# Dense pieces of the first two row tiles and of weight tile 0, row tile 1 in two transfers, low part of the rows last, eight warm-up products

### What is the reference?

```python
def reference(x, mem, g_norm, w_in, sinks, rel_bias, g_mem, w_mem_kv, w_out, g_final):
    hn = rms_norm(h, g_norm[layer])                 # h is x: 1024 x 2048
    proj = hn @ w_in[layer]
    (aq, ak, av, bq, bk, bv, iq, ik, iw, cq, gate) = jnp.split(proj, split_points, axis=-1)
    oa = sliding_window_sink_attention(...)
    ob = indexed_sparse_attention(...)              # top-256 keys of all 1024 rows: needs bk of all rows
    oc = memory_cross_attention(...)
    y = jnp.concatenate([oa, ob, oc], axis=-1) * jax.nn.silu(gate)
    h = h + y @ w_out[layer]
    return rms_norm(h, g_final)
```

### What does the change do?

Row tiles 0 and 1 and weight tile 0 are laid out in DRAM piece by piece, each piece contiguous. Row tile 1 comes in two transfers of 512 columns with a semaphore each. For tiles 0 (beyond its first quarter) and 1, TensorE waits for the rows' high part, does high x high and low x high for the four heads, and only then waits for the rows' low part. The warm-up products go from 11 to 8. The helper `x_parts(k)` counts the pieces of row tiles 0 to k.

```diff
--- before.py
+++ after.py
@@ -74,7 +74,7 @@
 XHALF = 2
 NPIECE = 2 * (NMEM // P)
 PIECE = D // 2
-WARM = 11
+WARM = 8
 
 
 
@@ -360,6 +360,7 @@
         self.fin_dve = sem("fin_dve")
         self.out_stored = sem("out_stored")
         self.x_first = [sem(f"x_first{i}") for i in range(2)]
+        self.x_second = sem("x_second")
         self.w_first = sem("w_first")
         self.w_high_first = sem("w_high_first")
         self.w_low_first = sem("w_low_first")
@@ -367,6 +368,21 @@
         self.w_loaded = [sem(f"w_loaded{i}") for i in range(NPLACE)]
         self.x_loaded = [sem(f"x_loaded{i}") for i in range(NX)]
         self.xn_loaded = sem("xn_loaded")
+
+
+def first_weights(w_stream, half):
+
+    n = P * XQ
+    return w_stream[n * half:n * half + n].rearrange("(p w) -> p w", p=P)
+
+
+def x_piece(xT, k, a, z):
+
+    at = P * (SEQ * k + a)
+    return xT[at:at + P * (z - a)].rearrange("(p w) -> p w", p=P)
+
+
+X_PIECES = [[(0, XQ), (XQ, 512), (512, SEQ)], [(0, 512), (512, SEQ)]]
 
 
 def hybrid_layer(nc, xT, x_first, x_own, memT, mem_rows, w_stream, sinks, rel_bias_t, g_final, mask_b, mask_a, out):
@@ -545,18 +561,19 @@
                 if k >= NX:
                     sp.wait_ge(s.x_low, x_parts(k - NX))
                     sp.wait_ge(s.xsq_done, k - NX + 1)
-                sp.dma_start(x_raw[:, k % NX, :], xT[k]).then_inc(s.x_loaded[k % NX], 16)
+                sp.dma_start(x_raw[:, k % NX, :], x_piece(xT, k, 0, SEQ)).then_inc(s.x_loaded[k % NX], 16)
 
 
             sp.dma_start(x_gained[:, 0:NGAIN + XQ], x_first).then_inc(s.x_first[0], 16)
-            w0 = w_stream[TILE_AT[0]:TILE_AT[1]].rearrange("(p w) -> p w", p=P)
-            sp.dma_start(raw_of(0, 256, 512), w0[:, 256:512]).then_inc(s.w_loaded[RAW_AT[0]], 16)
-            sp.dma_start(x_raw[:, 0, XQ:512], xT[0, :, XQ:512]).then_inc(s.x_first[1], 16)
-            sp.dma_start(x_raw[:, 0, 512:SEQ], xT[0, :, 512:SEQ]).then_inc(s.x_loaded[0], 16)
+            sp.dma_start(raw_of(0, 256, 512), first_weights(w_stream, 1)).then_inc(s.w_loaded[RAW_AT[0]], 16)
+            sp.dma_start(x_raw[:, 0, XQ:512], x_piece(xT, 0, XQ, 512)).then_inc(s.x_first[1], 16)
+            sp.dma_start(x_raw[:, 0, 512:SEQ], x_piece(xT, 0, 512, SEQ)).then_inc(s.x_loaded[0], 16)
             for k in range(KT):
                 if k == 1:
                     tile(k)
-                    x_tile(k)
+                    for f in range(2):
+                        cols = slice(512 * f, 512 * f + 512)
+                        sp.dma_start(x_raw[:, 1, cols], x_piece(xT, 1, cols.start, cols.stop)).then_inc((s.x_second, s.x_loaded[1])[f], 16)
                 if k > 1:
                     x_tile(k)
                     tile(k)
@@ -662,7 +679,10 @@
                 act.activation(hn_hi[:, 0, 0, cols], x_raw[:, 0, cols], ACT.Copy, scale=gT[:, 0:1]).then_inc(s.x_high, 1)
 
             def x_high_half(k, f):
-                act.wait_ge(s.x_loaded[k], 16)
+                if k == 1 and f == 0:
+                    act.wait_ge(s.x_second, 16)
+                else:
+                    act.wait_ge(s.x_loaded[k], 16)
                 act.activation(hn_hi[:, f, k, :], x_raw[:, k, 512 * f:512 * f + 512], ACT.Copy, scale=gT[:, k:k + 1]).then_inc(s.x_high, 1)
 
             def high(n):
@@ -719,8 +739,7 @@
                 act.wait_ge(s.h_ready, i + 1)
                 act.activation(fin_junk[:, a:z], h_res[:, a:z], ACT.Square, accum_out=fssq[:, i:i + 1]).then_inc(s.sq_out, 1)
 
-            w0 = w_stream[TILE_AT[0]:TILE_AT[1]].rearrange("(p w) -> p w", p=P)
-            act.dma_start(raw_of(0, 0, 256), w0[:, 0:256]).then_inc(s.w_first, 16)
+            act.dma_start(raw_of(0, 0, 256), first_weights(w_stream, 0)).then_inc(s.w_first, 16)
 
             act.wait_ge(s.ident_ready, 1)
             act.activation(warm[:, 0:1], ident[:, 0:1], ACT.Copy)
@@ -1411,13 +1430,24 @@
                         first_heads((0, 1), 0, lo, x_hi, False)
                         pe.wait_ge(s.w_low_dve, 1)
                         first_heads((2, 3), 0, lo, x_hi, False)
+                        pe.wait_ge(s.x_high, 2)
+                        first_heads(range(BH), 1, hi, x_hi, False)
+                        first_heads(range(BH), 1, lo, x_hi, False)
                         pe.wait_ge(s.x_low, 2)
-                        for h in range(BH):
-                            first_heads((h,), 1, hi, x_hi, False)
-                            first_heads((h,), 1, hi, x_lo, False)
-                            first_heads((h,), 1, lo, x_hi, False)
+                        first_heads(range(BH), 1, hi, x_lo, False)
                         continue
-                    pe.wait_ge(s.x_low, x_parts(k) - (fs == (0,)))
+                    if k < XHALF:
+
+                        f = fs[0]
+                        pe.wait_ge(s.x_high, x_parts(k) - (f == 0))
+                        for part, t in ((hi, hn_hi), (lo, hn_hi), (hi, hn_lo)):
+                            if t is hn_lo:
+                                pe.wait_ge(s.x_low, x_parts(k) - (f == 0))
+                            for h in range(BH):
+                                last = pe.matmul(bank[2 * h + f], part[:, P * h:P * h + P], t[:, f, k, :], start=k == 0 and part is hi and t is hn_hi,
+                                                 stop=False, skip_group_check=True)
+                        continue
+                    pe.wait_ge(s.x_low, x_parts(k))
                     for h in range(BH):
                         cols = slice(P * h, P * h + P)
                         last = three([bank[2 * h + f] for f in fs], hi[:, cols], lo[:, cols],
@@ -1792,6 +1822,8 @@
             t = wm[n - T_MV, :, 512:1024]
         else:
             t = np.concatenate([wo[m, :, c:c + 512] for m, c, _ in out_parts(n)], axis=1)
+        if n == 0:
+            t = np.stack([t[:, 0:XQ], t[:, XQ:2 * XQ]])
         tiles.append(np.ascontiguousarray(t).reshape(-1))
     return np.concatenate(tiles)
 
@@ -1815,7 +1847,7 @@
     def given(name, shape):
         return nc.dram_tensor(name, shape, F32, kind="ExternalInput").ap()
 
-    xT = given("x_turned", (KT, P, SEQ))
+    xT = given("x_turned", (KT * P * SEQ,))
     x_own = given("x_own", (P, D))
     memT = given("mem_turned", (4, P, 4, NMEM))
     mem_rows = given("mem_rows", (NMEM // P, P, D))
@@ -1852,7 +1884,8 @@
         rows = np.ascontiguousarray(blocks[order])
         b, a = masks(core)
         turned = np.ascontiguousarray(rows.reshape(SEQ, D).T.reshape(KT, P, SEQ))
-        in_maps.append({**common, "x_own": rows[OWN], "x_turned": turned,
+        pieces = [turned[k, :, a:z].reshape(-1) for k, cols in enumerate(X_PIECES) for a, z in cols]
+        in_maps.append({**common, "x_own": rows[OWN], "x_turned": np.concatenate(pieces + [turned[len(X_PIECES):].reshape(-1)]),
                         "x_first": np.ascontiguousarray(np.concatenate([gains, turned[0, :, 0:XQ]], axis=1)), "mask_b": b, "mask_a": a})
     nc = bacc.Bacc("TRN2", target_bir_lowering=False, num_devices=CORES, dynamic_dma_scratch_size=256)
     build_program(nc)
```

### What does the profiler show before the change?

How to read it: one execution, slowest core, us unless ns; L and a number is a source line. 1 busy time by engine, 2 the same in 40 slices (tenths; PEclk the granted TensorE clock), 3 DMA queues, 4 the chain that set the end, 5 groups by cost and what they waited for, 6 DMA issues and landing times.

```text
span 445.7 us, 6318 instructions; the slowest of 8 cores (442.9 to 445.7 us)
## 1 busy us (share of the span) xinstructions
PE 435.0 (98%) x2252; PEld 365.4 (82%) x2252; DVE 336.9 (76%) x617; ACT 273.0 (61%) x414; POOL 94.3 (21%) x51
## 2 busy tenths in 40 slices
PE   8999999999999999999999999999999999999992
PEld 8788888888888878888888888778899988888872
DVE  2597756364379999999999996567976565588994
ACT  4747738363377566666666577658763445577772
POOL 0000000003504656665565531021010000000000
PEclk9999999999999999999999999999999999999997
DMA  7579964534159999999999966986098527999903
GB/s 200 141 232 254 230 156 162 188 98 118 47 185 267 290 288 329 317 286 291 293 273 305 300 197 182 231 219 210 0 265 256 143 72 235 328 344 332 326 37 96
DMA packets 36923, 97.23 MB, mean 218 GB/s; under 512 B 4572, under 2 KB 7644, under 8 KB 36892
## 3 DMA queue, kind: packets, MB, share of 16 engines
q1 hardware_dynamic: 32924, 89.88, 65.2%
q10 hardware_dynamic: 3968, 6.95, 6.5%
HBM read 94.97 MB, written 1.58 MB: 217 GB/s over the span
## 4 chain that ended last, share of the span: by engine, by line
PE 77%; DVE 10%; DMA 4%; ACT 4%; issue 3%; POOL 1%; SPq 0%; ACTq 0%; DVEq 0%; POOLq 0%
PE bank L1381 21%; PE bank L1385 20%; PE bank L1383 20%; DVE w_lo L1012 5%; PE bank L1451 3%; PE bank L1542 2%; DMA x_gained<-x_turned 2%; PE bank L1595 2%; PE bank L1497 2%; PE bank L1498 2%; PE bank L1499 2%; DMA w_raw<-w_stream 1%; ACT w_hi L680 1%; DVE W L1139 1%; DVE memT_lo L1334 1%
## 5 line engine op out<-in xcount | busy, mean ns | idle before, releaser
L680 ACT ACTIVATE w_hi<-w_raw 128x512 fp32r<-128x512 f32 (+2 forms) x124 | 101.3, 822 | 55.8 <-PE bank L1385 33.6
L1012 DVE TENSOR_TENSOR w_lo<-w_raw,w_hi 128x512 fp32r<-128x512 f32 (+2 forms) x102 | 92.1, 914 | 37.0 <-ACT w_hi L680 36.7
L1381 PE MATMUL bank<-w_hi,hn_hi 128*128 128x512 f32 (+2 forms) x304 | 104.8, 379 | 0.2 <-POOL w_lo L622 0.2
L1385 PE MATMUL bank<-w_hi,hn_lo 128*128 128x512 f32 (+2 forms) x304 | 103.0, 373 | 0.0
L1383 PE MATMUL bank<-w_lo,hn_hi 128*128 128x512 f32 (+2 forms) x304 | 103.0, 373 | 0.0
L1381 PEld LDWEIGHTS bank<-w_hi,hn_hi 128*128 128x128 f32 x304 | 56.9, 188 | 11.4 <-POOL w_lo L622 0.9
L1385 PEld LDWEIGHTS bank<-w_hi,hn_lo 128*128 128x128 f32 x304 | 57.2, 188 | 10.3
L1383 PEld LDWEIGHTS bank<-w_lo,hn_hi 128*128 128x128 f32 x304 | 57.2, 188 | 9.8
L622 POOL TENSOR_TENSOR w_lo<-w_raw,w_hi 128x1024 fp32r<-128x1024 f32 (+1 forms) x22 | 51.9, 2360 | 60.8 <-DVE w_lo L1012 33.1
L1381 PE MATMUL bank<-hn_hi,w_hi 128*128 128x512 f32 x124 | 39.5, 392 | 0.3 <-DVE hn_lo L986 0.3
L1385 PE MATMUL bank<-hn_hi,w_lo 128*128 128x512 f32 x124 | 39.2, 390 | 0.0
(11 more groups left out here) (227 smaller groups left out, 725.4 us busy)
## 6 DMA issues: line engine op xcount, KB each, us to landing
w_raw<-w_stream SPq DMA_DIRECT2D x57, 512.0 KB, 6.0
w_raw<-w_stream SPq DMA_DIRECT2D x64, 256.0 KB, 5.0
x_gained<-x_turned SPq DMA_DIRECT2D x15, 512.0 KB, 6.9
w_raw_own<-w_stream SPq DMA_DIRECT2D x14, 512.0 KB, 6.2
w_raw_out<-w_stream SPq DMA_DIRECT2D x12, 512.0 KB, 6.8
w_raw_early<-w_stream SPq DMA_DIRECT2D x9, 512.0 KB, 6.9
w_raw_early<-w_stream SPq DMA_DIRECT2D x16, 256.0 KB, 6.8
w_raw_idx<-w_stream SPq DMA_DIRECT2D x5, 512.0 KB, 5.6
```

The lines of the kernel that those rows point to most:

```text
L680: act.activation(w_hi[:, n % NW, 0:w], raw, ACT.Copy).then_inc(s.w_high, 1)
L1012: dve.tensor_tensor(dst, raw, hi.bitcast(F32), ALU.subtract).then_inc(s.w_low_dve, 1)
L1381: pe.matmul(d, hi, r, start=start, stop=False, skip_group_check=mixed)
L1385: last = pe.matmul(d, lo, r, start=False, stop=stop, skip_group_check=mixed)
```

### What were the times without the change?

| what | value |
|---|---|
| median of 3 executions | 449.68 us (448.1 to 450.21) |
| profiled execution, its own time | 447.52 us |
| its span (slowest core; all cores 442.9 to 445.7) | 445.7 us |
| TensorE busy | 435.0 us, 98% of the span |
| VectorE busy | 336.9 us, 76% |
| ScalarE busy | 273.0 us, 61% |
| TensorE in the chain that ended last | 77% |
| VectorE / DMA / ScalarE in that chain | 10% / 4% / 4% |

### Did it help?

New time over old: 0.9972, so close to no change.

| | before | after |
|---|---|---|
| median of 20 executions | 450.07 us | 448.75 us |
| range of the 20 | 448.1 to 469.52 us | 447.29 to 450.45 us |
| ratio, 95% interval | | 0.9972, 0.9959 to 0.9985 |
| profiled execution, own time | 447.52 us | 448.71 us |
| span of its slowest core | 445.7 us | 446.9 us |

The kernel is faster by 0.28%, some 1.3 us. The profiled execution of before was faster than all 20 timed ones, so the two slowest spans cannot be subtracted; what follows goes by stages of all eight cores and by more traces.

A forecast was written before the change was run, and what follows sets the result against it. TensorE, 98% busy, was taken as the bound, its early start capped by tile 5's inputs. From 449.68 us, some 0.7 us gained gives 449.0 us; put at 448.6 us as the median may sit high, range 447.0 to 450.0 us.

The forecast's parts named there:

- The step that failed: Opening: TensorE starts tile 1 at about 11.9 us instead of 12.79 us, 0.9 us sooner; some 0.7 us should pass.
- high part first: Tiles 0 and 1: drops the rows' low part's step (1.42 us for two, 0.7 us for one) from both waits.
- up to 1.2 us if the dense pieces land sooner: Opening transfers: upper end of the gain passed on, where some 0.7 us was expected.
- The cap: Tile 5: low weights end at 34.67 us, TensorE starts at 34.73 us; inputs move only as ScalarE and transfers do.
- one half-tile copy, 0.67 us: ScalarE's queue, with the square at 14.01 us, moves up 0.67 us as row tile 1 comes in two transfers; caps the gain.
- The starting level: Whole kernel before: 449.68 us, a median that may sit high, as the profiled execution took 447.52 us.
- The other side: Opening: late inputs idle TensorE, its clock rises later, row tile 1 comes later; about 450.8 us; slower by over 0.5%: 0.07.

### Why the time came as predicted, for another reason

The forecast was 448.6 us, 0.7 to 1.2 us gained, and the change made the kernel go from 450.07 to 448.75 us, ratio 0.9972. That the number agrees is in part luck: the forecast credited the wrong side with the gain, and its errors nearly cancelled.

**Main cause: the transfers.** Dense pieces of row tile 0 and weight tile 0 with row tile 1 in two transfers, and nothing else, took 448.81 us, ratio 0.9975 (0.9961 to 0.9990). Eight warm-ups and the rows' low part last, and nothing else, took 449.71 us, ratio 0.9996 (0.9976 to 1.0016), on the same chip. These intervals share the stretch from 0.9976 to 0.9990. Put together with the low part last alone and eight warm-ups alone, the kernels with the old transfers had a mean of 449.46 us, the one with the new transfers 448.85 us: 0.6 us between them, 0.2 to 1.0 us at 95%. Some tenths of a microsecond from TensorE's side are not ruled out by the times.

**How it reaches the time.** The metric is the slowest core. With the pieces of row tile 0 laid out as before, six traces have its second half landed on the last core at 8.52 to 10.41 us and row tile 2 at 12.69 to 13.96 us; with dense pieces, four traces have 8.20 to 8.80 us and 12.09 to 12.49 us. (A fifth, in which the square of row tile 0 was taken early and row tile 3 issued before row tile 2 landed, has 8.11 and 13.53 us.) The means differ less (11.6 to 12.7 against 11.7 to 12.0 us for row tile 2): mainly the late cores are cut off. ScalarE and SyncE hand each lateness on, as row tile 3 is issued 2.74 us after row tile 2 lands on every core of those ten, and at tile 5 the inputs are just in time. A core's end follows the end of its tile 5 with a correlation of 0.80 and 1.25 us per us, over the 72 cores of ten traces that were not held at a granted clock of 0.81 (0.76 and 1.36 without five cores whose clock fell for a while, told next). The last tile 5 of a trace ended at 42.2 us in the mean of five traces with both old layout and one transfer (40.8 to 43.0), at 40.8 us in that of four with dense pieces (40.2 to 41.3). This path is argued from traces of one execution each and is not shown by a test of its own: the first pair taken alone would say the opposite (40.8 us before, 41.3 us after), and a trace of two transfers alone has 41.3 us.

**A second path, which the forecast did not have.** Where the second half of row tile 0 came late, TensorE stood idle, and on five cores, after 1.75 to 2.35 us without work, its granted clock fell to 0.50, the lower of its two levels (1.2 GHz), for a stretch that cost 1.7 us. All five had the old pieces. Without them the last tile 5 of the five old traces ended at 41.3 us in the mean in place of 42.2 us. In the timed executions 42 of 864 cores with old pieces and 2 of 392 with dense pieces had the low mean clock that goes with it (0.991 or less). This is the smaller part, though: on the chip where the transfers alone gained 1.0 us in the mean (449.87 to 448.85 us), the executions of before without such a core still had 449.65 us, so it makes some 0.2 us of the 1.0 us.

**The step that failed** is the one that makes TensorE's earlier start the gain. The forecast said that high part first lets tile 1 start 0.9 us sooner, and that 0.7 us of it passes to the end; the dense layout was only an upper end, "up to 1.2 us if the dense pieces land sooner". Two traces with equal transfers, one with TensorE's side and one without, show TensorE 0.57 us ahead at the end of tile 1 (17.45 against 18.02 us, mean of the cores) and 0.07 us ahead at the end of tile 5 (40.16 against 40.23 us). So 0.57 us was won at tile 1 in place of 0.9 us, and 0.07 us passed in place of 0.7 us. The two were taken on different executions, but the times say the same: the whole change (0.9972) gains no more than its transfers alone (0.9975).

**The cap was named rightly, but not what makes it.** That tile 5's inputs are just in time is what the runs show: five cores of the changed kernel wait for low weights at tile 3 or 5. The forecast had them move only as ScalarE and the transfers do. ScalarE itself, though, stands idle for 4.0 us there, until VectorE has done 54 small copies for the bias tables (4.3 us) and a sum of squares; from low weights of tile 4 ready to those of tile 5 ready it is 7.72 to 7.74 us on every core of every trace. No run moved these copies away, so what that would bring is open. The forecast also moved ScalarE's queue up by one half-tile copy, 0.67 us, because row tile 1 comes in two parts. That copy does not set the queue: on the slowest core ScalarE next waits 0.87 us for row tile 2 itself, which landed at 12.93 us on the last core with two transfers alone.

**The starting level.** The forecast supposed that the median of three before, 449.68 us, sat high since the profiled execution took 447.52 us. It was the other way round: over 20 executions before has 450.07 us and none below 448.1 us. So the start was 0.4 us too low, and the forecast then took 0.4 us more off it without ground. From the true 450.07 us its own gain of 0.7 us would have given 449.4 us. The true gain was larger by 0.6 us, and so the errors nearly cancelled.

**The other side**, a late rise of TensorE's clock from fewer warm-ups or a late row tile 1, did not make any kernel slower: no kernel's ratio is above 1, eight warm-ups alone had 0.9991 (0.9971 to 1.0012), and with two transfers all of row tile 1 landed at 10.53 us in the mean in place of 10.23 us, and at 11.26 us in place of 11.43 us on the last core.

The Trainium skill, "DMA: Bandwidth & Descriptors", section "Latency and other measured facts", tells of copies that slow down when the rows of a tile lie a large power of two apart in HBM, and advises to pad the pitch or to lay tiles out contiguously. Its figures are for pitches of 512 KiB to 8 MiB; here the pitch was 4 KB for the row pieces and 2 KB for the weight pieces, so it is not shown that the cause is the same. The traces agree with the advice only in part: no sooner landing of row tile 0 in the mean, a smaller spread over the cores. The same section puts HBM access at 0.2 us on average and 2 us at high load; the cores' landings of one transfer spread more than that, from 6.13 to 9.22 us in one execution of the old layout, and no run here isolates the memory's part.

Open: how much is the layout's and how much the second transfer's. On a chip where the kernel before took 448.68 us, dense pieces alone took 448.32 us, ratio 0.9989 (0.9977 to 1.0001), two transfers alone 448.57 us, ratio 0.9994 (0.9979 to 1.0008). Also open is what taking the square of row tile 0 early would bring: it made the low weights of tile 5 ready 3.1 us sooner, but on a chip whose TensorE was too slow to use them.

### What carries over to other kernels?

On eight cores read a stage's inputs on all cores and ask for the last, not for the mean or for the core that happened to be slowest in one profile: here, chip by chip, the last core's landing came 0.2 to 1.5 us sooner, while the mean went from 0.2 us later to 0.7 us sooner. Before counting an earlier start of the busiest engine, follow its inputs some tiles on; a start 0.57 us sooner had shrunk to 0.07 us four tiles later. Ask also what a long wait does to the engine that waits: its granted clock can fall after it, as it did on five cores here. When an engine off the main path idles there, look at what the one before it is doing: here 54 small copies on VectorE stood between the inputs and TensorE. A single profile may be the fastest execution of all, so take the level from the timed runs.

### What was not expected of the hardware?

Pieces of equal size, read in packets of the same 2 KB, landed within 1.0 to 1.5 us over the eight cores where they were contiguous in DRAM and within 2.3 to 3.3 us where their rows lay 4 KB apart (second half of row tile 0, last core less first), with no clear gain in the mean. A wait of TensorE of 1.75 to 2.35 us was followed by a stretch at a granted clock of 0.50 on five cores, while waits of 1.71 and 2.24 us on two others were not. Of the experiments' three chips one held four cores in two of its three traces and all eight in the third at a granted clock of 0.81, from some time before 15 us to beyond 110 us. They stood lower in pairs and not by die: cores 0, 1, 4 and 5 in one execution, while 2, 3, 6 and 7 had their full clock and spans of 442.6 to 445.2 us in place of some 464 us. The kernels of this chip had medians of 466.0 to 467.6 us; one execution of the kernel before, with all cores at full clock, took 449.76 us.
